# Projection from unnormed x, a search whose first round finds sign and digit, and reordered work between its counts, in a decoder step on one core

**Profiler page.** The page is one execution under the profiler, slowest core; times in us unless marked ns, Lnnn a source line. Parts: engine busy times, 40 slices in busy tenths (PEclk is TensorE's granted clock), DMA queues, the critical chain, the costliest instruction groups (busy, mean ns, idle before and its releaser), DMA issues.

```text
span 1211.6 us, 15000 instructions
## 1 busy us (share of the span) xinstructions
PE 1147.9 (95%) x5862; PEld 509.1 (42%) x5863; DVE 373.6 (31%) x888; ACT 221.9 (18%) x445; POOL 54.3 (4%) x70
## 2 busy tenths in 40 slices
PE   7999889999999999999999999999999899999997
PEld 5876558864333333333333333333323233333332
DVE  2167871434222313222222222132212121222222
ACT  1237541442111110101010111111110101010102
POOL 2038100000000000000000000000000000000000
PEclk9999999998999999999999999999999999999999
DMA  9336338797999999999999999999999999999994
GB/s 371 102 110 246 141 124 311 278 376 290 397 431 425 428 427 428 428 427 427 428 428 427 428 427 427 428 426 429 427 427 427 428 427 428 427 426 429 427 429 204
DMA packets 44245, 451.92 MB, mean 373 GB/s; under 512 B 5516, under 2 KB 6440, under 8 KB 18055
## 3 DMA queue, kind: packets, MB, share of 16 engines
q1 hardware_dynamic: 41695, 436.94, 86.2%
q0 software_dynamic: 2480, 14.02, 3.0%
HBM read 448.56 MB, written 2.61 MB: 372 GB/s over the span
## 4 chain that ended last, share of the span: by engine, by line
PE 62%; DMA 21%; DVE 12%; ACT 2%; issue 2%; POOL 1%; SPq 0%; DVEq 0%; another core or an unknown queue 0%; ACTq 0%; POOLq 0%
PE psum L1238 21%; DMA mem<-in_w_up_dram 21%; PE psum L1275 16%; PE psum L719 5%; PE psum L1225 3%; PE psum L1013 2%; DVE mem L2202 2%; PE psum L1189 2%; DVE mem L2194 2%; DVE mem L2197 1%; PE psum L1216 1%; ACT mem L1686 1%; DVE mem L1950 1%; DVE mem L2199 1%; PE psum L1203 1%
## 5 line engine op out<-in xcount | busy, mean ns | idle before, releaser
L1238 PE MATMUL psum<-mem 128*64 128x512 f32 x2048 | 457.6, 596 | 14.0 <-DMA mem<-in_w_up_dram 13.4
L1238 PEld LDWEIGHTS psum<-mem 128*64 128x64 f32 x2048 | 142.8, 137 | 304.1 <-issue 274.8
L1275 PE MATMUL psum<-mem 128*64 128x512 f32 x1024 | 236.9, 600 | 0.0
L1275 PEld LDWEIGHTS psum<-mem 128*64 128x64 f32 x1024 | 66.6, 136 | 133.2 <-issue 112.6
L2194 DVE TENSOR_SCALAR mem<-psum 128x512 f32<-128x512 f32 x32 | 22.1, 691 | 275.3 <-PE psum L1238 275.3
L1686 ACT ACTIVATE mem<-mem 128x512 f32<-128x512 f32 x32 | 20.1, 629 | 467.6 <-DVE mem L2194 467.6
L2189 DVE TENSOR_TENSOR mem<-mem,psum 128x528 f32<-128x528 f32 x64 | 45.1, 704 | 130.4 <-PE psum L1225 130.4
L1412 ACT ACTIVATE mem<-psum 128x512 f32<-128x512 f32 (+5 forms) x129 | 62.9, 550 | 105.8 <-PE psum L719 46.1
L1225 PE MATMUL psum<-mem 128*128 128x264 f32 x256 | 65.5, 398 | 0.0
L2179 DVE TENSOR_SCALAR mem<-mem 128x64 f32<-128x64 f32 x99 | 24.9, 309 | 127.0 <-PE psum L1210 99.4
L1181 PE MATMUL psum<-mem 128*64 128x512 f32 x256 | 61.9, 605 | 1.0 <-DVE mem L2110 1.0
(11 more groups left out here) (343 smaller groups left out, 851.6 us busy)
## 6 DMA issues: line engine op xcount, KB each, us to landing
mem<-in_w_up_dram SPq DMA_DIRECT2D x128, 2048.0 KB, 32.7
mem<-in_w_down_dram SPq DMA_DIRECT2D x64, 2048.0 KB, 34.0
mem<-in_w_in_dram SPq DMA_DIRECT2D x8, 868.0 KB, 15.1
mem<-in_cache_mem_k_dram SPq DMA_DIRECT2D x1, 4096.0 KB, 19.9
mem<-in_cache_mem_v_dram SPq DMA_DIRECT2D x1, 4096.0 KB, 14.7
mem<-in_w_o_dram SPq DMA_DIRECT2D x1, 3072.0 KB, 12.1
mem<-in_w_mk_dram SPq DMA_DIRECT2D x2, 1024.0 KB, 7.1
mem<-in_w_mv_dram SPq DMA_DIRECT2D x1, 2048.0 KB, 10.5
```

Source lines behind the costliest of these rows:

```text
L1238: ins = pe.matmul(ps[64 * o:64 * o + 64, :], lhs, w[:, k % 2, g * 1024 + o * 512:g * 1024 + (o + 1) * 512], start=False, stop=(k == 7), sk ...
L1275: ins = pe.matmul(pso[64 * o:64 * o + 64, :], lhs, w[:, k % 4, o * 512:(o + 1) * 512], start=(k == 0), stop=(k == 7), skip_group_check=True)
```

**Timings so far.**

- three runs: 1211.68, 1212.4, 1212.5 us; median 1212.4
- the profiled execution: 1213.48 us, span 1211.6 us
- PE busy: 1147.9 us, 95% of the span
- DVE, ACT, POOL busy: 31%, 18%, 4%
- HBM traffic: 448.56 MB read, 372 GB/s over the span

**Task.**

```python
q, k, v, u, qi, ki, wi = project_in(rms_norm(h, norm_mix), w_in, pos)   # rope on q, k, qi, ki
score = indexer_scores(qi, wi, ki_all, pos_q, pos_k)     # samples: 2049 keys each, relu, weighted by wi
_, sel = lax.top_k(score, topk)                          # prompt: 64 of 256; samples: 256 of 2049
attn = attend_selected(q, ksel, vsel, valid)
pool = pool_mixer(u, prefix, pos, pool_w, pool_scale)    # window means of 2, 4, 8, 16 rows, minus u
h = h + concat(attn, pool) @ w_o
mk, mv = mem_kv(mem_prompt, w_mk, w_mv)                  # then memory attention
h = h + moe(rms_norm(h))                                 # top 4 of 32 experts, 12 MB of weights each
y = rms_norm(h)
```

**Patch.**

- **Projection from unnormed x.** Transposes of x run row group by row group, each when its rows have landed, with the gains' turn after the first. ACT writes `xnT` as x times gain, without 1/rms; DVE copies x to `hT`. `rs` moves behind block 1 of the projection and goes to `rstd_b`. The factor 1/rms is applied later: into the cosine and sine tables (DVE, once), to the rows of tiles 13 and 4 that have no rope (one DVE multiply more in each `rotate`), and to `UT` (POOL, one multiply of all four tiles, ahead of its wait for the selection).
- **Search.** The first scan tries candidates of both signs: rows 0 to 7 of a sample the positive first digits, rows 8 to 15 negative ones. One count gives sign and digit; the multiplication by the sign is done in that gap. The pass that counted the greater scores is gone: the last round keeps its count (`row_cnt`), a new PE product (`ge`) spreads it, and DVE works out how many equal ones to keep; `drop` is written from a comparison with the threshold.
- **Order between counts.** `cnt` comes after 5, 10 and 14 value turns (before: 11, 13, and after the memory's turn); `st` stands behind count 0, `un` behind the values, the memory's turn ahead of count 3, the halves of the `mk` products between counts 3 to 7, and `pw` and the first `pT` behind the last count. `take_logits` and the other neighbours of DVE's rounds move by one, `pool_samples` stands in round 1. `mv` 1 is split 2 + 6 instead of 4 + 4, and `mkT` stands ahead of `spT`.
- The sign of the spread table changes with the mask, and semaphores of the gathers are shared.

```diff
+    below = 0x80000000 + ((i - 7) << ROUNDS[0]) - 1
+    shift[:, 0] = np.where(i < 8, i << ROUNDS[0], np.where(i < 15, below, 0xFF7FFFFF))
+    steps = shift.astype(np.uint32).view(np.float32)
+    steps[:, 8] = i + 1
...
-    js += [("gainT",), ("rs",)]
-    js += [("z", m) for m in Z_FIRST]
+    js += [("z", m) for m in Z_FIRST] + [("rs",)]
...
-    js += [("z", 7), ("z", 8), ("un",), ("st",)]
+    js += [("z", 7), ("z", 8)]
...
-    js += [("vt", i) for i in range(11)] + [("cnt", 0)]
-    js += [("lg", 1, g, o) for g in range(2) for o in range(2)] + [("vt", 11), ("vt", 12), ("cnt", 1)]
-    js += [("vt", 13), ("vt", 14), ("vt", 15)] + [("memT", k) for k in range(0, KD, 2)] + [("cnt", 2)]
-    js += [("mk", 0), ("cnt", 3), ("cnt", 4), ("mk", 1), ("cnt", 5), ("cnt", 6)]
-    js += [("pw", g) for g in range(4)] + [("pT", 0, 0, g) for g in range(2)] + [("cnt", 7), ("mv", 0)]
+    js += [("vt", i) for i in range(5)] + [("cnt", 0)]
+    js += [("st",)] + [("vt", i) for i in range(5, 10)] + [("cnt", 1)]
+    js += [("lg", 1, 0, o) for o in range(2)] + [("vt", i) for i in range(10, 14)] + [("cnt", 2)]
+    js += [("lg", 1, 1, o) for o in range(2)] + [("vt", 14), ("vt", 15), ("un",)]
+    js += [("memT", k) for k in range(0, KD, 2)] + [("cnt", 3)]
+    js += [("mk", 0), ("cnt", 4), ("cnt", 5), ("mk", 1), ("cnt", 6), ("cnt", 7), ("ge",)]
+    js += [("pw", g) for g in range(4)] + [("pT", 0, 0, g) for g in range(2)] + [("mv", 0)]
     js += [("pT", 1, kt, g) for kt in range(2) for g in range(2)]
     js += [("mv", 1)] + [("mb", c) for c in range(4)] + [("mbn",)]
-    js += [("pv", 0), ("pv", 1)]
-    js += [("spT", g) for g in range(4)] + [("spn",), ("mkT", 0), ("mkT", 1), ("spv",), ("spo",)]
+    js += [("pv", 0), ("pv", 1), ("mkT", 0), ("mkT", 1)]
+    js += [("spT", g) for g in range(4)] + [("spn",), ("spv",), ("spo",)]
...
-            pool.wait_ge(S("selected"), 1)
             for g in range(4):
                 wait_drained(pool, "z", 5 + g)
+            wait_drained(pool, "rs")
+            pool.tensor_tensor(UT[:, :, 16:16 + NT], UT[:, :, 16:16 + NT],
+                               rstd_b.unsqueeze(1).to_broadcast([P, 4, NT]), ALU.mult).then_inc(S("u_scaled"), 1)
+            pool.wait_ge(S("u_scaled"), 1)
+            pool.wait_ge(S("selected"), 1)
...
-            pe.wait_ge(S("x_in"), 48)
-            for k in range(KD):
-                b = take(pe, "xT", k)
-                for t in range(3):
-                    r = ROWS[t]
+            for t in range(3):
+                pe.wait_ge(S(f"x_in{t}"), 16)
+                r = ROWS[t]
+                for k in range(KD):
+                    b = banks[bank_of(number["xT", k])]
                     ins = pe.transpose(b[:, t * P:t * P + r], x_nat[0:r, t, k * P:(k + 1) * P], ident[0:r, 0:r])
-                done(ins, "xT", k)
-            pe.wait_ge(S("gains_in"), 64)
-            b = take(pe, "gainT")
-            done(pe.transpose(b[:, 0:28], gn[0:28, :], ident[0:28, 0:28]), "gainT")
-            b = take(pe, "rs")
-            pe.wait_ge(S("ones_set"), 1)
-            pe.wait_ge(S("xdiag_ready"), 3)
-            for r in range(3):
-                w = ROWS[r]
-                ins = pe.matmul(b[:, r * P:r * P + w], ones[0:w, :], xdiag[0:w, r, 0:w], start=True, stop=True)
-            done(ins, "rs")
+                    if t == 2:
+                        done(ins, "xT", k)
+                if t == 0:
+                    pe.wait_ge(S("gains_in"), 64)
+                    b = banks[bank_of(number["xT", 0])]
+                    pe.transpose(b[:, 384:412], gn[0:28, :], ident[0:28, 0:28])
...
+                if k == 1:
+                    b = take(pe, "rs")
+                    pe.wait_ge(S("ones_set"), 1)
+                    pe.wait_ge(S("xdiag_ready"), 3)
+                    for r in range(3):
+                        w = ROWS[r]
+                        ins = pe.matmul(b[:, r * P:r * P + w], ones[0:w, :], xdiag[0:w, r, 0:w], start=True, stop=True)
+                    done(ins, "rs")
...
-                for half in range(2):
-                    if half == 1:
-                        pe.wait_ge(S("w_mk_hi_in"), 16)
-                    memory_product("mk", t, (w_mk_lo, w_mk_hi), half)
-                    count(3 + 2 * t + half)
+                memory_product("mk", t, (w_mk_lo, w_mk_hi), 0, 4)
+                count(4 + 2 * t)
+                pe.wait_ge(S("w_mk_hi_in"), 16)
+                memory_product("mk", t, (w_mk_lo, w_mk_hi), 4, KD)
+                count(5 + 2 * t)
+            b = take(pe, "ge")
+            pe.wait_ge(S("row_count"), 1)
+            done(pe.matmul(b[:, 0:1], const("block16"), small[:, 13:14], start=True, stop=True), "ge")
...
-            memory_product("mv", 1, (w_mv_lo, w_mv_hi), 0)
+            memory_product("mv", 1, (w_mv_lo, w_mv_hi), 0, 2)
...
-            for k in range(0, KD, 2):
+            act.wait_ge(S("gains_ready"), 1)
+            for k in range(KD):
                 b = result(act, "xT", k)
-                copy(hT[:, k, :], b[:, 0:NT], "xT", k)
+                act.activation(xnT[:, k, :], b[:, 0:NT], ACT.Copy, scale=gains[:, k:k + 1]).then_inc(S("xn_ready"), 1)
...
+            b = result(dve, "xT", 0)
+            dve.tensor_copy(gains[:, 0:28], b[:, 384:412]).then_inc(S("gains_ready"), 1)
+            for k in range(KD):
                 b = result(dve, "xT", k)
+                dve.wait_ge(S("xn_ready"), k + 1)
                 dve.tensor_copy(hT[:, k, :], b[:, 0:NT]).then_inc(drained("xT", k), 1)
-            b = result(dve, "gainT")
-            dve.tensor_copy(gains[:, 0:28], b[:, 0:28]).then_inc(drained("gainT"), 1)
-            wait_drained(dve, "gainT")
-            for k in range(KD):
-                wait_drained(dve, "xT", k)
             b = result(dve, "rs")
-            scale_tokens(0, b[:, 0:NT])
-            for k in range(KD):
-                dve.wait_ge(S("xn_ready"), k + 1)
-            dve.sem_inc(drained("rs"), 1)
+            dve.tensor_copy(rstd_b, b[:, 0:NT]).then_inc(drained("rs"), 1)
+            wait_drained(dve, "rs")
+            dve.wait_ge(S("consts_in"), 16)
+            dve.tensor_tensor(const("cos"), const("cos"), rstd_b, ALU.mult).then_inc(S("dve_step"), step())
+            link(dve.tensor_tensor(const("sin"), const("sin"), rstd_b, ALU.mult))
...
+                if m in (4, 13):
+                    own, rest = (kvT, slice(64, P)) if m == 4 else (kiT, slice(64, 72))
+                    dve.tensor_tensor(own[rest, :], own[rest, :], rstd_b[rest, :], ALU.mult
+                                      ).then_inc(S("dve_step"), step())
...
+                if r == 1:
+                    pool_samples()
+                elif r in (2, 3):
+                    take_logits(1, r - 2)
+                elif r == 4:
                     max_logits(1, 0, 4)
-                elif r == 4:
+                elif r == 5:
                     max_logits(1, 1, 4).then_inc(S("max_p"), 1)
-                elif r == 5:
+                elif r == 6:
...
-            dve.memset(small[:, 4:5], 0.0)
-            link(dve.tensor_scalar(cum_s, XS, 0.0, None, ALU.is_ge, ALU.add, accum_out=cnt))
-            link(dve.tensor_scalar(neg, cnt, float(TOPK_S), None, ALU.is_lt))
-            dve.tensor_scalar(kreq, neg, float(NKEY + 1 - 2 * TOPK_S), float(TOPK_S), ALU.mult, ALU.add)
-            link(dve.tensor_scalar(neg, neg, -2.0, 1.0, ALU.mult, ALU.add))
-            link(dve.tensor_scalar(ZS, XS, neg, None, ALU.mult))
-            dve.tensor_copy(cand, const("steps")[:, 0:1].bitcast(I32)).then_inc(S("cand0"), 1)
-            dve.wait_ge(S("cand0"), 1)
-            for r in range(8):
+            need, below, upper, part, offset, row_cnt = (small[:, n:n + 1] for n in (8, 9, 10, 11, 12, 13))
+            steps_at = [const("steps")[:, r:r + 1] for r in range(9)]
+
+            link(dve.tensor_scalar(cum_s, XS, steps_at[0], None, ALU.is_ge, ALU.add, accum_out=cnt))
+            dve.tensor_scalar(sat, cnt, float(TOPK_S), None, ALU.is_ge).then_inc(S("enough"), 1)
+            beside_round(0)
+            b = result(dve, "cnt", 0)
+            link(dve.tensor_scalar(below, b[:, 0:1], 8.5, None, ALU.is_lt))
+            link(dve.tensor_scalar(sign, below, -2.0, 1.0, ALU.mult, ALU.add))
+            dve.tensor_scalar(part, b[:, 0:1], -8.5, sign, ALU.add, ALU.mult).then_inc(drained("cnt", 0), 1)
+            dve.tensor_scalar(kreq, below, float(NKEY + 1 - 2 * TOPK_S), float(TOPK_S), ALU.mult, ALU.add
+                              ).then_inc(S("dve_step"), step())
+            dve.tensor_scalar(ZS, XS, sign, None, ALU.mult).then_inc(S("dve_step"), step())
+            wait_drained(dve, "cnt", 0)
+            link(dve.tensor_scalar(bits, part, -0.5, float(1 << ROUNDS[0]), ALU.add, ALU.mult))
+            link(dve.tensor_tensor(cand, bits, steps_at[1].bitcast(I32), ALU.bitwise_or))
+            for r in range(1, 8):
                 link(dve.tensor_scalar(cum_s, ZS, small[:, 5:6], None, ALU.is_ge, ALU.add, accum_out=cnt))
```

(27 more changed lines are left out.)

151 lines of the change are left out of this document (73 added, 78 removed).

**Estimate beforehand.** The expert stage was taken as bound by DMA bytes, its clock starting at PE's first read. Gains of 3.0 + 2.4 + 5.2 - 2.2 = 8.4 us ahead of it gave 1212.4 - 8.4 = 1204.0 us, range 1200.5 to 1208.0.

**After the run.** Change in run time: -0.38%.

The changed kernel takes 1208.14 us, the median of nine runs (1206.73 to 1209.97), against 1212.5 of nine beside it: the ratio is 0.9962, with a 95% interval of 0.9954 to 0.9971. It was measured twice more beside the experiments: 1205.92 (five runs, ratio 0.9942, 0.9929 to 0.9955) and 1207.04 (six runs, 0.9959, 0.9946 to 0.9972). Over its twenty runs the median is 1206.99, against 1212.65 over the 38 runs of the kernel before that stand beside the experiments: 5.7 us faster. Forecast were 8.4.

The account below looks back on a forecast made before the run.

Parts of the forecast that it names:

- start and projection: Front of the kernel: projection starts 4.5 us earlier, less the `rs` products inside it and two added multiplies; gain 3.0 us.
- un and st away: Behind the projection: without un and st the eighth key block is out 5.5 us behind tile 8, not 7.9; gain 2.4.
- merged first round: Search: sign scan, product and first digit scan become one scan with small steps, 7.9 to 5.5 us; gain 2.4.
- rounds 2 to 8: Search, second to eighth scan: 28.5 us becomes 25.7 through the new order of PE's work; gain 2.8.
- tail: Last search flag to value products: PE, not DVE, is last and has more work there; minus 2.2 us.
- This takes the half speed to last 4.9 us from the start as now: Projection: assumes PE's 1.2 GHz period still lasts 4.9 us from the projection's earlier start.
- the 17 us: Start: PE at 1.2 GHz beyond 17 us would show the prediction wrong.
- the price of the two multiplies: Rotations of tiles 13 and 4: one more DVE multiply each, about 0.4 us, ahead of waiting PE transposes; minus 0.8.
- Rival 2: PE's clock doesn't follow the earlier start, costing 2.2, or one later 1.2 GHz stretch, 1.7: 1206.2 us; chance 0.14.
- Rival 3: VectorE is late at the scores through POOL's multiply of the U tiles: 2.4 us more, 1206.4; chance 0.08.
- one-for-one passage: Expert stage: a microsecond won ahead of the experts comes off the end one for one, one inside their loop nothing.
- no weights hold anything up: Projection weights cause no wait; w_o still lands 12 us behind the prompt values and ahead of its use.

Follow-up runs that it names:

- the one with the gains later: Changed kernel with VectorE's multiplies ahead of their waits, memory keys and second value product late, gains turned behind x's second block, 1/rms diagonals behind x's copies: 1200.02 us.
- the old start: Changed kernel with the previous order of the start, `rs`, `gainT` and the scaling put back: 1207.56 and 1206.88 us in two sets of runs.
- the experiment that moved one: Changed kernel with VectorE's causal minimum of the second block issued ahead of the first block's selection: 1207.77 us.
- the run without it: Changed kernel with the previous start, `un` and `st` back ahead of the samples' logits, and samples' pooling between VectorE's selections: 1208.04 us.
- three small edits: Against the changed kernel: VectorE's multiplies ahead of their waits; memory keys and second value product late; gains turned later with 1/rms diagonals behind x's copies. Together 1200.02 us.

**Why the prediction was right and where it wasn't.**

It said faster, by 8.4 us, to 1204.0, with 1200.5 to 1208.0 around it. It is faster; the first median lies 0.14 us above that range, the median of all twenty runs, 1206.99, within it; and the gain is 5.7 us. The terms of its sum, and what was measured in their place:

| term | forecast | pair of profiles | experiment, at 0.993 |
|---|---|---|---|
| start and projection | 3.0 | 3.6, at the end of tile 8 | 1.5 (in the plain times between 1.6 and -0.2) |
| un and st away | 2.4 | 1.7, up to the first scan | 1.85, with what it costs in the search |
| merged first round | 2.4 | 2.2 | 2.6, with the idle time that the old search brings |
| rounds 2 to 8 | 2.8 | 1.9 | none |
| tail | -2.2 | -1.9 | none |
| sum | 8.4 | 7.4 at the value products, 6.7 at the first expert | not added: the terms overlap |

The whole change gained 5.7. The pair of profiles shows more, as the profiled run before was slower than its medians and the one after the fastest of its nine: the one before holds half-speed stretches behind its wait at 63 us (1.7) and in its third round (1.5), the one after none ahead of 120 us.

**The start is the step that failed.** Its parts held one by one: 4.4 us earlier (4.5), `rs` 0.92 (0.7), the multiplies 0.96 (0.8). Nor was it the rise: "This takes the half speed to last 4.9 us from the start as now" was a guess that single profiles miss both ways, 3.1 to 6.1 us in the ten with the new start, but their mean is 4.2. (In the first profile PE stood at 1.2 GHz until 18.0 us, beyond the 17 us that the prediction names as a sign of being wrong; it cost 0.6.) What failed is the price of the two multiplies. The sum has them as 0.8 us of waiting and no more, and the two idle times that they lengthen, 0.79 to 1.28 and 1.48 to 1.95, are the places where PE fell back to 1.2 GHz in nine cases in ten profiles, 1.5 to 1.7 us a time. The traces leave 2.1 us of the 3.0 where no such stretch comes; at 0.993 1.5 are left, and next to nothing in the plain times. That the fall is caused by the lengthening, and not by waits that were there before, is open. Rival 2 ("one more stretch at 1.2 GHz later, 1.7: 1206.2", chance 0.14) names this mechanism and deserved more than its chance; that its 1206.2 lies near 1206.99 is partly luck, as rounds 2 to 8 and the samples' move came out short as well. The profiles show the rise at 3.1 to 6.1 us for the same code (the ten less the one with the gains later). The Trainium skill (TensorE: Matmul & The Clock Gate, "What's actually happening") says that the gate's observation runs free, so that the point of the rise varies from run to run; the profiles agree, but where the page has it vary by 500 ns either way, it varied by 1.5 us either way here. That an idle time of 1.3 us brings a fall in some runs and not in others is seen in three profiles of one kernel.

**Contention was weighed at one place and came at others.** Rival 3 has DVE late at the scores through POOL's multiply. It was late, by 0.36 us more than with the old start and not by 2.4: the multiply lengthened one step (0.35 to 0.71), and POOL's copies, which the earlier keys brought under DVE's selection, cost 1.7 and 1.6 more at L1895 and L1887. DVE's selection started 3.5 us earlier than before and ended 0.4 us earlier (107.45 against 107.87). In the selections each two-input DVE instruction of 0.29 to 0.43 us that met a POOL copy at its start took 1.86 to 2.01 us, and the experiment that moved one gave the same. The Trainium skill (SBUF — State Buffer, "Who interferes with whom") says that a VectorE instruction with two SBUF inputs and a GpSimd one that reads SBUF exclude each other for a whole instruction; the trace agrees. The prediction asked this about the instruction that the change adds, and not about those that the change moves together. Its evidence was also misread: the product by the sign (L1946), under which one addition took 1.61 us, reads one SBUF tensor and not two. A true case stood in the trace of before: one of DVE's additions at L1855, 350 to 418 ns by its minimum and median, took 1992 ns under a copy that ran from 83.29 to 85.28. The last copies there, 98.60 to 102.3, fell on one-input searches for maxima, which kept their 0.41 to 0.43 us; what the change did was to move them onto two-input instructions.

**Rounds 2 to 8** came out 0.9 short: the samples' pooling does not fit the round trip (4.19 for 3.7 forecast, 0.5 of it by the run without it), and in the round behind the memory's turn the count came late, with DVE idle for 0.49 (4.76 for 4.2). Part of it is again the clock: PE now waits 1.48 us ahead of the second count, ten of the thirteen profiles with the new order have a half-speed stretch that begins between 114 and 121 us, and the six gaps take 26.24 and 26.25 us in the two profiles of kernels with the new start and search that have none, 26.5 to 26.6 in the others. Also the 7.46 us of the third round before held a half-speed stretch: its sixteen memory transposes took 3.44 us, for 1.97 at full speed. So up to 1.5 of the 1.9 gained there may be the clock of that one execution; what the kernel before does in its other runs isn't known.

**Right were** the merged round, by the profiles; the tail, with PE last at the masks and DVE's drop ready 2 us earlier; the one-for-one passage of what is gained ahead of the experts (7.4 us at the value products, 7.4 at w_o, 6.7 at the first expert, the rest by stretches near 267 and 281 us); and that no weights hold anything up.

**What to carry to other kernels.**

Price a new wait on TensorE twice: by its length, and by the 1.5 us or so at half speed that can follow it, as it did here behind waits of 1.3 to 2 us. The same may hold for one taken away: three small edits at such waits brought 7.0 us more by the medians, 4.7 at the same clock, against 5.7 for the whole change. Follow a gain through the stages behind it: what moving `un` and `st` won ahead of the search was mostly paid back between its scans. When an edit moves one engine's work against another's, look at which two-input instructions of VectorE fall under long GpSimd ones, and don't move one instruction out of the way but all that would come next. With a spread of 1 to 6 us between runs, read a step of under 2 us in the trace between two marks and take the clock of every run beside its time.

**What was not expected of the hardware.**

- The same code at the start stood at half speed for 3.1 to 6.1 us. The mean granted clock of single runs lay between 0.988 and 0.998, within one kernel up to 0.008 apart; over all runs 0.001 less went with 0.84 us more.
- PE fell to half speed behind idle times of 1.28 and 1.95 us in some executions and not in others of the same code.
- One-input instructions of VectorE waited for a running POOL instruction too. The step of the selection, 0.35 us alone, took 0.70 to 0.84 in all ten profiles with POOL's multiply of the U tiles, and ended 0.15 to 0.16 us behind that multiply each time. The product by the sign, 1.29 alone, took 1.48 to 1.56 where it began under one of POOL's additions, and 1.82 where an addition began 0.02 us behind it. The searches for maxima (`MAX8`, `MATCH_REPLACE8`), one-input too, kept their 0.41 to 0.43 us under the same multiply.
